# Front of a mixer layer: loads, products and passes in another order

**Trace summary.** One profiled execution on the slowest core, in us unless ns is written; L12 is line 12 of the kernel. 1 busy time (PEld: TensorE's weight loads), 2 busy tenths in 40 slices (PEclk: granted clock), 3 DMA queues, 4 the chain that ended last, 5 costly groups with the idle time before them and its releaser, 6 DMA issues.

```text
span 777.5 us, 10536 instructions; the slowest of 8 cores (773.8 to 777.5 us)
## 1 busy us (share of the span) xinstructions
PE 710.2 (91%) x3147; PEld 284.9 (37%) x3147; DVE 409.9 (53%) x446; ACT 414.1 (53%) x514; POOL 154.4 (20%) x124
## 2 busy tenths in 40 slices
PE   3575887999999999999999999999999999999990
PEld 0131332333333333333344444444444444444440
DVE  0141775466566665465554536655335565655675
ACT  1143645999999999999964233212222132232311
POOL 1045420000000000000013323380002132232346
PEclk9997999999999999999999999999999999999995
DMA  8979550011111211100026664442100122211232
GB/s 248 342 218 287 168 159 1 14 42 43 47 40 49 68 42 48 42 14 21 14 96 244 242 234 172 157 143 76 60 1 32 78 82 82 82 68 68 82 109 108
DMA packets 23112, 80.16 MB, mean 103 GB/s; under 512 B 2833, under 2 KB 5393, under 8 KB 20882
## 3 DMA queue, kind: packets, MB, share of 16 engines
q1 hardware_dynamic: 23058, 79.48, 31.5%
HBM read 64.52 MB, written 8.39 MB: 94 GB/s over the span
## 4 chain that ended last, share of the span: by engine, by line
PE 83%; DMA 5%; POOL 3%; DVE 2%; issue 2%; ACT 2%; SPq 2%; DVEq 0%; ACTq 0%; POOLq 0%
PE pb L786 18%; PE pb L842 18%; PE pb L761 16%; PE pb L1046 14%; PE pb L1053 7%; PE pb L1065 5%; DMA xst<-x_t 5%; PE pb L525 2%; PE pb L584 2%; DVE kT L658 1%; POOL mv L1008 1%; POOL rr L1010 1%; ACT rr L1015 1%; POOL hxT L391 1%; SPq L310 1%
## 5 line engine op out<-in xcount | busy, mean ns | idle before, releaser
L746 ACT ACTIVATE pt<-pb 128x1024 bf16<-128x1024 f32 x288 | 264.1, 1356 | 6.7 <-PE pb L761 6.7
L761 PE MATMUL pb<-qT,kT 128*128 128x512 bf16 x576 | 170.5, 378 | 2.2 <-DVE qT L676 2.2
L786 PE MATMUL pb<-pt,Vaug 128*128 128x512 bf16 x576 | 170.4, 377 | 0.4 <-ACT pt L746 0.4
L799 DVE RECIPROCAL rden<-pb 64x512 f32<-64x512 f32 x32 | 107.4, 3355 | 93.6 <-PE pb L786 93.5
L842 PE MATMUL pb<-hxT,wbf 128*128 128x512 bf16 x640 | 138.5, 379 | 0.0
L1046 PE MATMUL pb<-hxT,wgt 128*128 128x512 bf16 x512 | 115.7, 379 | 1.9 <-DVE ycv L949 1.9
L842 PEld LDWEIGHTS pb<-hxT,wbf 128*128 128x128 bf16 x640 | 62.6, 98 | 75.8 <-issue 0.5
L761 PEld LDWEIGHTS pb<-qT,kT 128*128 128x128 bf16 x576 | 55.2, 96 | 71.2 <-issue 2.7
L786 PEld LDWEIGHTS pb<-pt,Vaug 128*128 128x128 bf16 x576 | 37.0, 96 | 103.7 <-issue 103.4
L1027 ACT ACTIVATE sgc<-pb 128x512 f32<-128x512 f32 x32 | 19.1, 597 | 104.2 <-PE pb L1046 103.4
L1046 PEld LDWEIGHTS pb<-hxT,wgt 128*128 128x128 bf16 x512 | 50.0, 98 | 62.5 <-issue 2.3
(11 more groups left out here) (94 smaller groups left out, 605.4 us busy)
## 6 DMA issues: line engine op xcount, KB each, us to landing
wst<-w_blk SPq DMA_DIRECT2D x40, 512.0 KB, 4.2
wa<-w_ada SPq DMA_DIRECT2D x8, 1024.0 KB, 16.9
xst<-x_t SPq DMA_DIRECT2D x8, 1024.0 KB, 11.1
wst<-x SPq DMA_DIRECT2D x16, 512.0 KB, 3.3
out<-rr SPq DMA_DIRECT2D x16, 512.0 KB, 2.6
wst<-w_ada SPq DMA_DIRECT2D x8, 512.0 KB, 4.1
rdsw<-rden SPq DMA_DIRECT2D x32, 128.0 KB, 2.2
wst<-w_o SPq DMA_DIRECT2D x8, 512.0 KB, 3.9
```

Of the source, the lines that this page charges most:

```text
L746: act.activation(out=pt[i % 4][:], in_=Sps[i % 3][:], func=AF.Exp, scale=SM_SCALE).then_inc(s_exp, 1)
L761: ins = pe.matmul(Sps[i % 3][:, j * 512:(j + 1) * 512], lhsT=kT[:, h, kt * 128:(kt + 1) * 128], rhs=qT[:, qc, h, :], start=True, stop=True)
L786: ins = pe.matmul(accp[:, hh * 512:(hh + 1) * 512], lhsT=Vaug[:, kt, vbase:vbase + 128], rhs=pt[i % 4][:, j * 512:(j + 1) * 512], start=(k ...
L799: dve.reciprocal(out=rden[r][drow, :], in_=acc[drow, :]).then_inc(s_ad, 1)
```

**Timings so far.**

| what | value |
|---|---|
| median of 3 runs | 778.49 us (778.16 to 779.89) |
| profiled execution, its time | 778.52 us |
| profiled execution, span of the slowest core | 777.5 us |
| TensorE busy in the span | 710.2 us (91%) |
| first scores of the attention (L761) | 130.36 us |
| loads of x (xst<-x_t), each | 1024 KB |
| loads of a weight block (wst), each | 512 KB |
| modulation of four slices on GpSimd | 3.01 us |

**Reference program.**

```python
hx = x * (1 + scale_x[:, None, :]) + shift_x[:, None, :]     # adaLN, from silu(c) @ w_ada + b_ada
hc = ctx * (1 + scale_c) + shift_c
px, pc = _split_proj(hx @ w_in), _split_proj(hc @ w_in)      # compressed kv (128), rotary key (32), compressed q (256), ...
kn_c, v_c = _mla_kv(pc[5], kv_norm_g, w_ukv)                 # rms_norm(ckv) @ w_ukv: keys and values of 8 heads
kn_x, v_x = _mla_kv(px[5], kv_norm_g, w_ukv)
kr_x = _axial_rope(px[6], rope_tables)
qn_x, qr_x = _mla_q(px[4], q_norm_g, w_uq)                   # rms_norm(cq) @ w_uq
qr_x = _axial_rope(qr_x, rope_tables)
...
att_x = _mla_attend_blocked(qn_x, qr_x, kn_all, kr_all, v_all)
y_x = _mixer_out(px, att_x, conv_w, w_out_conv, w_out_mla, w_o)
x_new = _layer_norm(DEEPNORM_ALPHA * x + gate_x[:, None, :] * y_x, ln_g, ln_b)
```

**Modification.** The loads of x's second latent chunk are issued ahead of w_uq's halves (the first half of the chunk ahead of both, the second ahead of the last), and later halves of x ahead of rotary key copies and of the third rotary table. On TensorE the keys of a chunk come ahead of the sum of the queries' squares, and two instead of four heads' queries come ahead of the last compressed product. ScalarE makes the casts of w_in's third and fourth block before it squares the first latent chunk, takes the even keys before the queries' reciprocal root, and scales the halves of w_uq on either side of the queries' squares. VectorE takes odd keys and rotary terms before the queries' norm, and two heads before the keys' norm.

```diff
--- before.py
+++ after.py
@@ -39,9 +39,9 @@
 
 UPS = [("sk", 0, 0)]
 for _p in range(1, 6):
+    UPS += [("k", _p - 1, c) for c in range(4)]
     if _p >= 2:
         UPS.append(("sq", _p - 1, 0))
-    UPS += [("k", _p - 1, c) for c in range(4)]
     if _p < 5:
         UPS.append(("sk", _p, 0))
     UPS += [("v", _p - 1, kt) for kt in range(KCH[_p - 1][2], KCH[_p - 1][2] + KCH[_p - 1][3])]
@@ -348,18 +348,18 @@
         stream_dma(3)
         stream_dma(4)
         tab_dma(0)
+        x_dma(1, 0)
         stream_dma(5)
+        x_dma(1, 1)
         stream_dma(6)
-        x_dma(1, 0)
-        x_dma(1, 1)
         x_dma(2, 0)
         tab_dma(1)
+        x_dma(2, 1)
         krot_dma(0)
-        x_dma(2, 1)
         krot_dma(1)
         x_dma(3, 0)
+        x_dma(3, 1)
         tab_dma(2)
-        x_dma(3, 1)
         krot_dma(2)
         for u in range(7, 10):
             stream_dma(u)
@@ -465,31 +465,40 @@
                 act.copy(out=Vaug[:, kt, :].rearrange("p (c s d) -> p c s d", c=4, s=3)[:, :, 0:3:2, :],
                          in_=up_bank(("v", ci, kt)).rearrange("p (c t d) -> p c t d", c=4, t=2)).then_inc(s_vt, 1)
 
-        for p in range(6):
-            if p < 5:
-                W = KCH[p][1]
-                if p:
-                    act.wait_ge(*up_mm_count(("sk", p - 1, 0)))
-                square(p, 0, sqk[:, :W], bank(0)[:, :W])
-            if p >= 2:
-                rstd("sq", p - 1, rsq[:], 256.0)
-            if p >= 1:
-                even_keys(p - 1)
-            if p == 1:
-                w_cast(2)
-                w_cast(3)
-            if p < 5:
-                rstd("sk", p, rsk[:, :W], 128.0)
-            if p >= 1:
-                values(p - 1)
-            if 1 <= p < 5:
-                for h in range(2):
-                    if p >= 2:
-                        act.wait_ge(*up_mm_count(("sq", p - 1, 0)))
-                    square(p, 1 + h, sqq[:, h, :], bank(2 + h))
-            if p == 1:
-                scale_up(1)
-                scale_up(2)
+        def square_keys(ci):
+            W = KCH[ci][1]
+            if ci:
+                act.wait_ge(*up_mm_count(("sk", ci - 1, 0)))
+            square(ci, 0, sqk[:, :W], bank(0)[:, :W])
+
+        def square_queries(ci, h):
+            if ci >= 2:
+                act.wait_ge(*up_mm_count(("sq", ci - 1, 0)))
+            square(ci, 1 + h, sqq[:, h, :], bank(2 + h))
+
+        square_keys(0)
+        rstd("sk", 0, rsk[:, :NCTX], 128.0)
+        w_cast(2)
+        w_cast(3)
+        square_keys(1)
+        even_keys(0)
+        rstd("sk", 1, rsk[:], 128.0)
+        values(0)
+        scale_up(1)
+        square_queries(1, 0)
+        square_queries(1, 1)
+        scale_up(2)
+        for ci in range(2, 5):
+            square_keys(ci)
+            even_keys(ci - 1)
+            rstd("sq", ci - 1, rsq[:], 256.0)
+            rstd("sk", ci, rsk[:], 128.0)
+            values(ci - 1)
+            square_queries(ci, 0)
+            square_queries(ci, 1)
+        even_keys(4)
+        rstd("sq", 4, rsq[:], 256.0)
+        values(4)
 
     def tensor_0():
         pe.wait_ge(s_cs, 1)
@@ -597,17 +606,17 @@
         compressed(1, 3)
         for ci in range(2, 5):
             compressed(ci, 0)
+            keys(ci - 1)
             sum_queries(ci - 1)
-            keys(ci - 1)
             compressed(ci, 1)
             sum_keys(ci)
             values(ci - 1)
             compressed(ci, 2)
-            queries(ci - 1, range(0, 4))
+            queries(ci - 1, range(0, 2))
             compressed(ci, 3)
-            queries(ci - 1, range(4, 8))
+            queries(ci - 1, range(2, 8))
+        keys(4)
         sum_queries(4)
-        keys(4)
         values(4)
         queries(4, range(8))
 
@@ -669,9 +678,9 @@
             dve.tensor_tensor(out=t2[64:128, :], in0=bank(1)[0:64, :], in1=tab_k(n)[0:64, :],
                               op=ALU.mult).then_inc(s_t12, 1)
 
-        def queries(ci):
+        def queries(ci, heads):
             n = ci - 1
-            for h in range(8):
+            for h in heads:
                 dve.wait_ge(s_uqmm, 8 * n + h + 1)
                 dve.tensor_tensor(out=qT[:, n, h, :], in0=up_bank(("q", ci, h)), in1=(tab_qo if h % 2 else tab_qe)(n),
                                   op=ALU.mult).then_inc(s_uqe, 1)
@@ -684,14 +693,15 @@
         rotary_terms(1)
         norm_keys(1)
         for ci in range(2, 5):
-            norm_queries(ci - 1)
             odd_keys(ci - 1)
             rotary_terms(ci)
+            norm_queries(ci - 1)
+            queries(ci - 1, range(0, 2))
             norm_keys(ci)
-            queries(ci - 1)
+            queries(ci - 1, range(2, 8))
+        odd_keys(4)
         norm_queries(4)
-        odd_keys(4)
-        queries(4)
+        queries(4, range(8))
 
     def join_0(e):
 
```

**Effect.** The edit saved 0.51% of the run time.

The changed kernel takes 775.40 us in the median (773.98 to 776.24, 4 runs) beside 778.66 us (778.16 to 779.89, 4 runs) for the kernel before: a ratio of 0.9949, 95% interval 0.9935 to 0.9962, so 0.5% or 3.3 us faster. Forecast were 766.5 us and a range of 763.0 to 771.5 us.

What follows compares the result with a forecast made beforehand. In the front TensorE follows the data, held by late loads. Gains of 9 to 10 us, 0.7 to 1.3 three times and near 0.8 sum to 12 to 14, less about 2: predicted 766.5 us, range 763.0 to 771.5.

Steps and rivals of the forecast that it cites:

- The early loads: Front: with the second chunk's loads moved ahead, its compressed product ends near 62.5 instead of 72 us, 9 to 10 us gained.
- the one on the queries' norm: Steady chunks: the queries' norm comes later on ScalarE and may hold up the third product by some tenths of a us.
- The gain per chunk: Steady part: with keys first, eviction runs under the sum and next product, saving 0.7 to 1.3 us a chunk, three times.
- The tail's gain: Tail behind the steady chunks: the new order was to save near 0.8 us.
- The loads' own rate: Third and fourth chunks' loads, wanted earlier, run at the DMA rate; second rotary table behind half of x: about 2 us off.
- The way to a slower end: Early megabytes delay first chunk and weights, query norm behind four casts stalls chunks by 3 us: about 781 us; slower 0.04.
- The rest of the kernel: Stages after the front start earlier by the same amount and don't depend on the front otherwise.

**Why the prediction was wrong.**

**The early loads do what was forecast.** The second chunk's first compressed product was to end 9 to 10 us earlier. On core 1, from whose trace that was read, what follows it starts at 62.90 us in place of 71.95, 9.0 us earlier:

```profile
62.90 1.86 PE L576 MATMUL pb<-ckvn,wukv_bf 128*128 128x512 bf16 x4
```

Over eight cores the mean goes from 70.2 to 63.2, 7.0 us, for core 1 was the latest of them before. With the loads and the casts that free their buffers moved alone, the kernel took 771.88 us, a ratio of 0.9900 to the kernel before, and kept the whole of it.

**The step that failed is the one on the queries' norm.** The prediction said that the norm "comes later on ScalarE and may hold up the third product by some tenths". It looked at when ScalarE has the root, and not at what stands ahead of the norm on VectorE. That is the main cause of the measured outcome: the change puts the two rotary terms ahead of the norm, and these wait for the chunk's rotary product and, longer, for a table whose load cannot be issued before an older chunk's last query is evicted. On core 4 the root is ready at 84.70 us, the table lets the rotary terms start at 85.62, they take 1.4 us, and the norm starts at 87.06; TensorE waits 0.95, 1.70 and 1.83 us for the norm in the passes of the second, third and fourth latent chunk (chunks 2, 3 and 4), together 4.6 us in the mean of the cores. With the norm put back ahead of the rotary terms, and nothing else changed, these waits are gone and the kernel took a ratio of 0.9856 in place of 0.9949, 7.2 us less: 0.9856 of 778.49 us is 767.3 us, inside the forecast range. So this step, with what it does to the clock, is the miss but for about 1 us. With the loads of the two late tables left out and the order kept, the ratio was 0.9887, so the table makes up about 4.8 us of the 7.2, give or take 2 us by the intervals; the rest goes with the rotary terms' own time.

The order decides because VectorE does not pass over an instruction that waits. The Trainium skill, "TensorE: Matmul & The Clock Gate", table at its head, gives VectorE's queue as strictly first in, first out. The trace agrees: from 84.70 us the norm had its root, VectorE stood idle until 85.62, and the norm started only behind the rotary terms, 2.4 us after its root.

**The other part of the loss is TensorE's clock, which the prediction left out.** On core 4 the granted clock is 1.00 ahead of and through the stall of 1.70 us, falls after it, and stands at 0.50 for a while, which is 1.2 GHz in place of 2.4. The windows of core 4 in the changed kernel (stretch, its length, busy time of TensorE, its weight loads, VectorE, ScalarE and GpSimd, each with its instructions, granted clock, DMA share, GB/s):

```profile
84.50:86.20 1.70, 1.36 (x6) 0.35 (x4) 0.58 (x1) 1.31 (x3) 0.00 (x0) 1.00 1.13 213
86.20:87.90 1.70, 0.00 (x2) 0.03 (x1) 1.64 (x4) 1.70 (x5) 0.60 (x1) 1.00 0.94 263
87.90:90.30 2.40, 2.40 (x9) 0.93 (x10) 0.45 (x1) 0.44 (x1) 2.16 (x3) 0.71 1.02 411
90.30:92.00 1.70, 1.70 (x5) 0.58 (x4) 0.54 (x1) 0.60 (x1) 1.53 (x3) 0.50 0.35 140
92.00:94.00 2.00, 2.00 (x10) 0.93 (x9) 1.44 (x3) 0.00 (x0) 0.00 (x0) 0.92 0.00 0
```

At the full clock eight matmuls take 1.89 us and four 1.03. Behind the stall of 1.70 us the next eight, four and eight take 2.60, 1.91 and 2.06 us, and behind that of 1.83 us the next eight and four 3.24 and 1.41: 0.71 + 0.88 + 0.17 + 1.35 + 0.38 = 3.5 us longer. Together with the waits of 4.5 us that is 8.0 us on this core. With the norm put back ahead, the same core has 1.4 us of new waits for slices of x, which would leave 6.6 us less from the end of the second chunk's first product to the first scores; it is 62.8 - 56.3 = 6.5 us less. That the two are so close is in part luck, for two more differences of about 1 us nearly cancel: with the norm ahead the second product early in the front runs at the full clock, and the last sixteen matmuls of the front, behind a wait of 1.55 us, at a lower one. Core 4, changed kernel first (its last sixteen take 3.92 us), then with the norm ahead:

```profile
66.69 2.76 PE L534 MATMUL pb<-hxT,wbf 128*128 128x512 bf16 x8
```

```profile
66.45 1.89 PE L534 MATMUL pb<-hxT,wbf 128*128 128x512 bf16 x8
...
113.50 5.30 PE L593 MATMUL pb<-cqn,wuq_bf 128*128 128x512 bf16 x16 [1.55 <-DVE cqn L661]
```

The Trainium skill, the same page, "Part 1: The HAM clock gate", says that the throttled clock is the default and that activity releases it. The trace agrees in that the clock falls to half, 0.50, behind a stall and comes back, 0.92, while TensorE works on.

**The gain per chunk was sized rightly, but not reached.** The prediction had 0.7 to 1.3 us for each of three chunks from keys evicted under the sum and the next product. With the norm put back ahead, chunk 3 takes 14.05 to 14.16 us on the eight cores, from one sum of the queries' squares to the next, in place of 15.4, and the new order of products and passes is worth 3.4 us over the loads alone, where 3 times 0.7 to 1.3 and 0.8 for the tail make 2.9 to 4.7. In the changed kernel the same chunk took 15.65 to 17.70 us. The tail's gain, forecast as 0.8 us, came as 1.0: from the last chunk's first key or sum to the first scores it is 126.99 - 114.36 = 12.6 us in place of 130.36 - 116.75 = 13.6.

**The loads' own rate** was to cost about 2 us. On core 4 of the changed kernel the first products of chunks 3 and 4 wait for no slice of x; with the norm put back ahead, where the chunks are shorter, they wait 1.4 us in chunk 3 there, and 0.5 us in the mean of the cores.

**The way to a slower end** that was named, a query norm that stalls every chunk by 3 us, came near in size (8.0 us over three chunks on core 4) and was laid to the wrong engine: with ScalarE's root made earlier, ahead of three of the four even keys, the third product did not start earlier (5.64 us behind the sum of the queries' squares in place of 5.59).

**Added up.** The prediction's own terms make 11.9 to 14.7 us, which it gives as 12 to 14; less 2 us that is about 10 to 12, and the forecast took 12. Measured for the slowest core: 130.36 - 126.99 = 3.4 us at the first scores, and 3.3 us in the medians. The rest of the kernel passed on what the front gave it, as forecast.

**What to carry to other kernels.**

When work is reordered on an engine that runs in order, ask of each instruction that moves ahead what it waits for and when that comes: an instruction with a late input (here a table in one of two buffers) stalls all behind it, and costs nothing when it stands behind the work that others wait for. Price a new wait on TensorE with what the clock does after it, not by the wait alone; here, on the slowest core, 4.5 us of waits were followed by 3.5 us of slow matmuls. A large change of many parts is best read stage by stage: the start had gained 7 us in the mean, and the passes had taken back a third of it on the mean core and more than half on the slowest.

**What was not expected of the hardware.**

- Stalls of about the same length were followed by slow matmuls on one core and not on another. In chunks 3 and 4 on cores 2 and 3 waits of 1.46 to 1.83 us were followed by eight matmuls in 1.89 us each time; on core 4 waits of 1.70 and 1.83 us by 2.60 and 3.24 us. What tells them apart was not tried.
- With the loads of the late tables left out, all 16 waits of 0.95 us in chunks 3 and 4 were followed by a third product of 1.89 us.
- The fall is seen only after the work has begun again: on core 4 in chunk 3 the granted clock is 1.00 in the window of the stall itself and 0.71 in the next.
- TensorE's busy time on the slowest core rose from 710.2 to 711.4 us while the span fell by 3.1 us; slow matmuls count as busy.
